# Reordered opening and layer joints, and a DRAM scratch copy of the second layer's MLP weights, in an 8-core decoder trunk

## The diff under test

1. Opening. The q projection of the first step now stands before the norms of the second block of rows, and the k projection and the first v and g units behind them. The two Sin activations of each block of the position table are a unit of their own (`tsin`), placed later than the DVE work, and sine and cosine have an angle buffer each (`ta0`, `ta1`).
2. Joints. The indexer's scores start later in the stage ahead of the first pair (0.75 for 0.45); the stated need of that stage is 28 for 12, and 14 is added to that of the last stage. Six units of MLP 0's last part on half B come before the end of the merged part; twelve units of MLP 1 on half A are kept back until after it.
3. Casts. The second layer's MLP weights are cast once into DRAM scratch, 16 transfers laid into the stages of the sparse layer on half A; both halves of MLP 1 read the bf16 copy. The semaphores of the casts are shared by two groups each.

```diff
 def retention_units(first_loads):
-    out = [("ret0",)] + first_norms(0)
-    out += proj_units(0) + vg(0) + first_norms(1)
+    Q = proj_units(0)
+    out = [("ret0",)] + first_norms(0) + Q[:2] + [("tsin", 0)] + first_norms(1) + Q[2:3] + Q[3:] + vg(0)
...
         if 2 <= s < 10:
-            out.append(("cw", s - 2))
+            out.append(("cw", 0, s - 2, 0))
+            out.append(("cw", 0, s - 2, 1))
...
+        if s < 3:
+            C = C[:2] + [("tsin", s + 1)] + C[2:]
...
-        streams = [(u, lo, 1.0) for u, lo in ((X, 0.0 if m >= 0 else 0.45), (B, 0.0), (C, 0.12)) if u]
+        streams = [(u, lo, 1.0) for u, lo in ((X, 0.0 if m >= 0 else 0.75), (B, 0.0), (C, 0.12)) if u]
         if m < 0:
-            need += 12.0
+            need += 28.0
+        elif m == npair:
+            need += 14.0
...
     D0 = [(sparse_proj(0, True), 75.0)] + [(u, nd) for u, nd in sparse_stages(0)]
+    if CAST1:
+        for g in range(NG):
+            i = (0, 0, 1, 2, 3, 3, 4, 5)[g]
+            lo = (0.1, 0.55, 0.1, 0.2, 0.1, 0.55, 0.2, 0.1)[g]
+            D0[i] = (merge((D0[i][0], 0.0, 1.0), ([("cw", 1, g, 0), ("cw", 1, g, 1)], lo, lo + 0.4)), D0[i][1])
...
-    P.add("dp1")
-    P.extend([("ht", 1, 0, i) for i in range(4)])
+    P.extend([("ht", 1, 0, i) for i in range(4)] + m0b_t[:6] + [("dp1",)])
+    m0b_t = m0b_t[6:]
...
-    P.extend(deal(m1a[6:], D1))
+    held = len(m1a) - 12
+    P.extend(deal(m1a[6:held], D1))
     P.add("dend")
     P.extend([("ht", 1, 1, i) for i in range(5, HT)] + [("xm", 1, 1, t) for t in range(HT)])
-    P.extend(m1a_t + m1b + m1b_t)
+    P.extend(m1a[held:] + m1a_t + m1b + m1b_t)
...
             for i in range(2):
-                if tb or i:
-                    dve.wait_ge(sem["tab_a"], 2 * tb + i)
-                chained("tab_d", dve.tensor_scalar(out=b["ta"], in0=b["posf"][:, sl], scalar1=b["inv"][:, 0:1],
+                if tb:
+                    dve.wait_ge(sem["tab_a"], 2 * tb - 1 + i)
+                chained("tab_d", dve.tensor_scalar(out=b["ta%d" % i], in0=b["posf"], scalar1=b["inv"][:, 0:1],
                                                    scalar2=(math.pi / 2 if i else 0.0), op0=ALU.mult, op1=ALU.add))
-                reduce_angle("tab_d", b["ta"], b["tki"], b["tkf"])
+                reduce_angle("tab_d", b["ta%d" % i], b["tki"], b["tkf"])
...
-            if k < 2:
-                pool.wait_ge(sem["cw%d" % g], 32)
-                pool.dma_start(out=b[("wu%d", "wd%d")[isdn] % slot], in_=(X.cwu, X.cwd)[isdn][g]
+            if k < 2 or CAST1:
+                pool.wait_ge(sem["%s%d" % (("cw", "cx")[k // 2], g // 2)], 64)
+                pool.dma_start(out=b[("wu%d", "wd%d")[isdn] % slot], in_=X.cw[(k // 2, g, isdn)]
                                ).then_inc(sem["ws%d" % slot], 16)
```

More of the change, by code:

```diff
@@ L48 @@
 LAG = 3
+CAST1 = True
 class Plan:
@@ L110, in bc_last @@
     return ap2d.unsqueeze(2).to_broadcast([ap2d.shape[0], ap2d.shape[1], m])
-SEMS = """cw0 cw1 cw2 cw3 cw4 cw5 cw6 cw7 c_id c_mem c_pos0 c_pos1 c_pos2 c_pos3 c_inv c_dec c_gate c_gain0 c_gain1 c_gain2 c_gain3 c_inva c_invi c_gq c_gk c_gki
+SEMS = """cw0 cw1 cw2 cw3 cx0 cx1 cx2 cx3 c_id c_mem c_pos0 c_pos1 c_pos2 c_pos3 c_inv c_dec c_gate c_gain0 c_gain1 c_gain2 c_gain3 c_inva c_invi c_gq c_gk c_gki
 tab_d tab_a ld_x0 ld_x1 ld_x2 ld_x3 nrm_a nrm_p nrm_d nrm_t nrm_h nst0 nst1
@@ L553, in place @@
     at(62 * K, "tm0 tm1 tm2 tm3", [128, 512], F32)
-    at(70 * K, "ta", [128, 512], F32)
+    at(70 * K, "ta0", [128, 512], F32)
+    at(148 * K, "ta1", [128, 512], F32)
     at(72 * K, "tki", [128, 512], I32)
@@ L565, in place @@
     at(138 * K, "posi", [128, S], I32)
-    at(146 * K, "posf", [128, S], F32)
+    at(146 * K, "posf", [128, 512], F32)
     at(146 * K, "oT0 oT1", [128, 16, 128], BF16)
@@ L875, in act_program @@
     for kind, n, key in P.units:
-        if kind == "tab":
+        if kind == "tsin":
             tb = key[0]
@@ L879, in act_program @@
                 act.wait_ge(sem["tab_d"], 15 * tb + 8 + 7 * i)
-                act.activation(out=b[nm][:, tb * 512:(tb + 1) * 512], in_=b["ta"],
+                act.activation(out=b[nm][:, tb * 512:(tb + 1) * 512], in_=b["ta%d" % i],
                                func=AF.Sin).then_inc(sem["tab_a"], 1)
@@ L1057, in dve_program @@
                 dve.wait_ge(sem["c_inv"], 16)
-            chained("tab_d", dve.tensor_copy(out=b["posf"][:, sl], in_=b["posi"][:, sl]))
+            chained("tab_d", dve.tensor_copy(out=b["posf"], in_=b["posi"][:, sl]))
             for i in range(2):
-                if tb or i:
-                    dve.wait_ge(sem["tab_a"], 2 * tb + i)
-                chained("tab_d", dve.tensor_scalar(out=b["ta"], in0=b["posf"][:, sl], scalar1=b["inv"][:, 0:1],
+                if tb:
+                    dve.wait_ge(sem["tab_a"], 2 * tb - 1 + i)
+                chained("tab_d", dve.tensor_scalar(out=b["ta%d" % i], in0=b["posf"], scalar1=b["inv"][:, 0:1],
                                                    scalar2=(math.pi / 2 if i else 0.0), op0=ALU.mult, op1=ALU.add))
-                reduce_angle("tab_d", b["ta"], b["tki"], b["tkf"])
+                reduce_angle("tab_d", b["ta%d" % i], b["tki"], b["tkf"])
         elif kind == "n1":
@@ L1366, in pool_program @@
         elif kind == "cw":
[L1367 to L1371, removed]
+            l, g, isdn = key
+            if isdn:
+                src = I["mlp_w_down"][l][g * FG:(g + 1) * FG, :].rearrange("(j p) n -> p j n", p=128)
+            else:
+                src = I["mlp_w_up"][l][:, g * FG:(g + 1) * FG].rearrange("(k p) f -> p k f", p=128)
+            pool.dma_start(out=X.cw[(l, g, isdn)], in_=src).then_inc(sem["%s%d" % (("cw", "cx")[l], g // 2)], 16)
         elif kind == "wor4":
@@ L1551, in sp_program @@
                 sp.wait_ge(sem["tab_d"], 60)
+                sp.wait_ge(sem["tab_a"], 8)
             sp.dma_start_transpose(out=b["oT%d" % (t % 2)], in_=X.og[rows(t), :]
@@ L1771, in build @@
         X.hn = {w: dt("hn_" + w, [S, D], BF16, kind="Internal").ap() for w in ("m0", "dsa", "m1")}
-        X.cwu = [dt("cwu%d" % g, [128, KT, FG], BF16, kind="Internal").ap() for g in range(NG)]
-        X.cwd = [dt("cwd%d" % g, [128, NJ, D], BF16, kind="Internal").ap() for g in range(NG)]
+        X.cw = {(l, g, i): dt("cw%d%d%d" % (l, g, i), ([128, KT, FG], [128, NJ, D])[i], BF16, kind="Internal").ap()
+                for l in range(2) for g in range(NG) for i in range(2)}
         X.qd = dt("qd", [S, QKR], BF16, kind="Internal").ap()
```

## The program it belongs to

```python
def sq_relu_mlp(h, w_up, w_down):
    return jnp.square(jax.nn.relu(h @ w_up)) @ w_down

for i in range(DEPTH):                       # DEPTH = 2
    h = rmsnorm(x, attn_norm[i])
    j = i // N_MIXERS
    if i % N_MIXERS == 0:                    # retention: rope(q), rope(k), 4 heads,
        x = x + retention(h, ret_w_in[j], ret_out_norm[j], ret_w_out[j], positions)
    else:                                    # indexer scores -> top 256 -> masked attention
        x = x + sparse_attention(h, dsa_w_in[j], dsa_q_norm[j], dsa_k_norm[j],
                                 dsa_kidx_norm[j], dsa_w_out[j], positions)
    h = rmsnorm(x, mlp_norm[i])
    x = x + sq_relu_mlp(h, mlp_w_up[i], mlp_w_down[i])
```

## Baseline

| | before |
|---|---|
| time, median of 3 runs (lowest to highest) | 2560.12 us (2549.26 to 2782.11) |
| profiled execution: its time, its span | 2559.14 us, 2557.6 us |
| spans of the 8 cores | 2523.4 to 2557.6 us |
| PE busy, share of the span | 2078.5 us, 81% |
| DVE, POOL, ACT busy | 54%, 41%, 37% |
| granted TensorE clock, mean by core | 0.912 to 0.919 |
| chain that ended last: PE, DVE, issue, DMA | 57%, 12%, 9%, 9% |
| DMA moved; software queue, hardware queue | 264.52 MB; 26.5%, 21.1% of 16 engines' span |
| issue to landing, median: `cwu` and `cwd` written by casts | 31.9 and 40.7 us |
| issue to landing, median: SBUF from `cwu`, `cwd` | 6.5 and 5.6 us |
| issue to landing, median: SBUF from `mlp_w_up`, `mlp_w_down` | 9.3 and 9.2 us |

### One profiled run, no edit

The page is one execution under the profiler, slowest core; times in us unless marked ns, Lnnn a source line. Parts: engine busy times, 40 slices in busy tenths (PEclk is TensorE's granted clock), DMA queues, the critical chain, the costliest instruction groups (busy, mean ns, idle before and its releaser), DMA issues.

```text
span 2557.6 us, 38534 instructions; the slowest of 8 cores (2523.4 to 2557.6 us)
## 1 busy us (share of the span) xinstructions
PE 2078.5 (81%) x9136; PEld 863.6 (34%) x9136; DVE 1375.2 (54%) x2300; ACT 949.3 (37%) x1866; POOL 1042.0 (41%) x1171
## 2 busy tenths in 40 slices
PE   3679898799899996978897657687786885688999
PEld 1334343344334432422333223222232332233444
DVE  3554444344327853657767235679877675403344
ACT  2444444323211122524456424315354656651111
POOL 2335454323223333765452106777655550002432
PEclk8789999999999997988898888898897997898999
DMA  7448986544962744252122756523223130318552
GB/s 161 95 62 108 127 121 80 99 124 132 220 180 78 187 131 164 84 131 77 58 87 74 134 166 171 109 46 53 49 50 66 38 57 21 69 55 196 106 84 84
DMA packets 255119, 264.52 MB, mean 103 GB/s; under 512 B 146880, under 2 KB 204608, under 8 KB 250688
## 3 DMA queue, kind: packets, MB, share of 16 engines
q0 software_dynamic: 73440, 113.55, 26.5%
q1 hardware_dynamic: 181472, 148.52, 21.1%
HBM read 243.18 MB, written 82.31 MB: 127 GB/s over the span
## 4 chain that ended last, share of the span: by engine, by line
PE 57%; DVE 12%; issue 9%; DMA 9%; ACT 6%; POOL 4%; SPq 2%; DVEq 1%; ACTq 0%; POOLq 0%
PE ps L802 14%; PE ps L813 13%; PE ps L750 6%; PE ps L790 4%; PE ps L729 3%; PE ps L824 3%; DMA og_ret<-arena 3%; PE ps L867 3%; PE ps L856 2%; PE ps L844 2%; PE ps L847 2%; PE ps L858 2%; PE ps L837 2%; DVE arena L1142 2%; ACT arena L1010 2%
## 5 line engine op out<-in xcount | busy, mean ns | idle before, releaser
L813 PE MATMUL ps<-arena 128*128 128x512 bf16 x2048 | 504.2, 396 | 91.2 <-DVE arena L1142 45.1
L802 PE MATMUL ps<-arena 128*128 128x512 bf16 x2048 | 479.4, 389 | 42.8 <-DMA arena<-hn_m 23.4
L1142 DVE TENSOR_TENSOR arena<-arena,ps 128x512 f32<-128x512 f32 x512 | 338.3, 682 | 226.8 <-PE ps L813 217.5
L1439 POOL TENSOR_TENSOR arena<-arena 128x512 bf16<-128x512 f32 x256 | 271.9, 1066 | 402.7 <-ACT arena L944 389.6
L1493 POOL TENSOR_TENSOR arena<-arena 128x512 f32<-128x512 f32 (+3 forms) x280 | 309.6, 1106 | 249.9 <-DVE arena L1225 232.6
L944 ACT ACTIVATE arena<-ps 128x512 f32<-128x512 f32 x256 | 151.6, 595 | 577.9 <-PE ps L802 547.7
L813 PEld LDWEIGHTS ps<-arena 128*128 128x128 bf16 x2048 | 196.9, 100 | 352.0 <-issue 150.1
L802 PEld LDWEIGHTS ps<-arena 128*128 128x128 bf16 x2048 | 198.8, 100 | 297.8 <-issue 81.2
L750 PE MATMUL ps<-arena 128*128 128x512 bf16 x1024 | 247.7, 392 | 25.9 <-ACT arena L909 16.1
L1022 ACT ACTIVATE arena<-ps 128x512 bf16<-128x512 f32 x272 | 155.5, 593 | 154.7 <-PE ps L847 154.0
L1225 DVE TENSOR_SCALAR arena<-ps,arena 128x512 f32<-128x512 f32 (+3 forms) x280 | 181.7, 664 | 51.5 <-PE ps L837 29.3
(11 more groups left out here) (119 smaller groups left out, 2600.4 us busy)
## 6 DMA issues: line engine op xcount, KB each, us to landing
xs<-arena SPq DMA_DIRECT2D x48, 512.0 KB, 3.1
arena<-xs SPq DMA_DIRECT2D x48, 512.0 KB, 7.2
arena<-x SPq DMA_DIRECT2D x32, 512.0 KB, 4.8
arena<-cwu POOLq DMA_DIRECT2D x16, 1024.0 KB, 6.5
arena<-cwd POOLq DMA_DIRECT2D x16, 1024.0 KB, 5.6
arena<-mlp_w_up POOLq DMA_DIRECT2D x16, 1024.0 KB, 9.3
arena<-mlp_w_down POOLq DMA_DIRECT2D x16, 1024.0 KB, 9.2
arena<-ret_w_in POOLq DMA_DIRECT2D x8, 1024.0 KB, 26.1
```

The source lines that it names most:

```text
L802: ins = pe.matmul(out=ps[bk][:], lhsT=wup[:, kk, j * 128:(j + 1) * 128], rhs=hT[:, kk, tb * 512:(tb + 1) * 512], start=(kk == 0), stop=(kk ...
L813: ins = pe.matmul(out=ps[bk][:], lhsT=b["uT"][:, j, t * 128:(t + 1) * 128], rhs=wdn[:, j, half * 512:(half + 1) * 512], start=(j == 0), st ...
L1142: dve.tensor_tensor(out=xs, in0=xs, in1=ps[X.bank[(kind, n)][0]][:], op=ALU.add).then_inc(sem["dn_d"], 1)
L1439: pool.tensor_tensor(out=b["uT"][:, j, tb * 512:(tb + 1) * 512], in0=r, in1=r, op=ALU.mult).then_inc(sem["up_p"], 1)
```

## Expected

PE was taken as busy for 81% of the span, so only its idle time could be won: 12 + 25 + 10 + 10 - 20 = 37 us off 2560, giving 2523 us, with a range of 2480 to 2562 us.

## On the chip

Change in run time: +0.43%.

The changed kernel takes 2567.07 us in the median (2553.63 to 2813.61, 19 runs), the kernel before 2560.12 us (2549.26 to 2782.11, 19 runs). The ratio is 1.0043, with a 95% interval of 1.0022 to 1.0064: slower by a little, where faster was forecast. The ratios here leave out executions in which one die ran at a lower clock; those make the high ends of the ranges.

The account below looks back on a forecast made before the run.

Parts of the forecast that it names:

- PE's waits for normed rows: Opening: PE waited 28.7 us for DVE's normed rows before transposing; rope work behind the second block's norms wins some 12 us.
- the idle stretches at the joints: 1420 to 1560 and 2120 to 2190 us: of roughly 88 us idle on PE, moved MLP matmuls win 25.
- the two waits for the indexer's queries: PE's two waits for the indexer's queries, 38.9 us in all: 10 us more to be won.
- 62 idle us: PE from 1420 to 1560 us: busy 42.99 and 34.95 us of 70 each, so about 62 us idle.
- A cost of 20 us in half A: Casts share GpSimd's queue with first-layer weight loads, and mask transposes meet more traffic: 20 us lost.
- a gain of 10 us behind it: MLP 1's loads without float32: the 12.4 us of down-weight waits go, about 10 us won; nothing on half B.
- The waits for mask transposes: Attention already waited 34.9 us on mask transposes, which meet more traffic from the casts; part of the 20 us cost.
- A way to the other side: Weight loads behind casts land late, eight groups stall PE 8 us more than charged, joints only move idle time: about 2585 us.

## Review

### Why the prediction was wrong

**The opening.** It was priced at 12 us out of PE's waits for normed rows. It brought 24 us: with the opening alone the kernel takes 0.9906 (0.9887 to 0.9925) of before. The direction was right, the size half, and the source another: those waits grew from 28.7 to 33.8 us. What went were 28 us of waits of the projection matmuls in the first 200 us, 16.1 for ScalarE's copies out of PSUM and 12.1 for `ret_w_in`, while 13 us of new ones came. On the median core 16 us are won by the last transpose of the first norms; the rest isn't traced to one place.

**The joints: the step that failed.** The step was that MLP matmuls are moved into the idle stretches at the joints, which was to bring 25 us, and 10 more from the two waits for the indexer's queries. The joints cost 17 us instead: the kernel with the opening and casts but the old joints takes 0.9975 (0.9954 to 0.9997) of before, the whole change 1.0043 (1.0022 to 1.0064). Four things were missed.
- The matmuls didn't go where the forecast had them. Where it counted 62 idle us, at the joint between the halves, PE made 302 weight loads before, one for each matmul, and 295 after, and 62.2 us are idle still; from 2120 to 2190 us it is 184 and 167. The 14 added to the need of a half's last stage change nothing, since the plan gives that stage 0.0 us of MLP matmuls with the old value and with the new. What the new needs do is to raise the share of the stage at the start of half A, the one ahead of the first pair of row blocks, from 18.5 to 35.6 us by the plan's own prices, and to take as much from the others.
- The stage that got the matmuls had 7.4 us idle and received 14.6 us of work; the stages that gave them got no shorter, as PE there waits for other engines. In the longest of them its waits for DVE went from 18.2 to 28.5 us. Putting the old needs back, and nothing else, starts half B 13.0 us earlier, and takes away 15.7 of the 17.0 us that the joints cost between the first projections of the two halves. In half B the raised need gives some of it back: from its first projection to its last attention output the change takes 730.2 us, with the old needs 737.4 (mean of the cores, one execution each).
- The pause for the indexer's queries at the start of half A stands at a barrier, and the added MLP units come behind it in PE's order, so they can't cover it. It went from 15.8 us with the opening alone to 20.2 us with the joints added. The other one, in half B, is 23.9 us on the slowest core, for 22.0 before.
- The twelve units kept back until after half B's sparse layer, which runs mixed with MLP 1 on half A, take 20.8 us behind the last attention output and give 12.3 back in the stage that they left.

**The casts.** A cost of 20 us in half A and a gain of 10 us behind it were forecast. Half A lost 22.6 us with casts added to the opening alone, and 6.8 us came back from there to the end; timed, their net cost is 18 us, where 10 were forecast. PE's waits for the second layer's down weights did go: on the mean of the cores they were 10.7 us before and none with the opening and the casts; in the change 4.1 us of waits for its copy are there again, behind the last attention output. The stretch between the first scores and the first attention went from 53.2 to 64.4 us on core 0 with the same 193 matmuls, as the DMA share went from 0.53 to 1.07. That GpSimd's queue order was the cause is not borne out: plain copies with the same number of bytes, issued by ScalarE, cost 17.6 us between the first projections of the two halves, where the casts cost 16.2, and still made PE wait for weights. The waits for mask transposes, which the forecast also saw at risk, hardly moved: 17.5 us before and 16.5 in the change on the mean of the cores in that stage.

**The outcome's main cause** is thus twofold, and both parts act in the mixed stage of half A, the casts a little ahead of it too: 18 us for the casts' DMA traffic and 17 us for MLP matmuls moved to a stage that had no room for them, against the opening's 24 us. That makes 11 us more; the ratio 1.0043 is 11 us of 2560. The two costs are measured one behind the other, so the sum has to come out; each alone is uncertain by some 7 us (an estimate from the intervals). A way to the other side was named in the forecast (late weight loads, joints that only move their idle time), at 2585 us, but given too little weight. Its own terms, 35 us less from the joints and 8 us more for the casts, add up to 2566 us and not to 2585; 8 us for each of eight groups would make 2622.

### What to carry to other kernels

When a weight in a scheduler is changed, print what each stage gets before and after: here one of the two raised needs moved nothing (0.0 us with either value), and the other moved 17 us of work to a place that the forecast had not priced. Before filler work is moved into an idle stretch, price where it comes from: if the stage that gives it is set by another engine, it gets no shorter, and the move is paid in full as soon as the receiving gap is full. Check too on which side of the barrier the filler lands in the in-order list, because a wait that is booked under another name hasn't gone. A mean DMA share of 0.16 doesn't mean that 16 bulk copies are free: in the sub-stretch where the next stage's small transfers and weight loads fall due they drove the share to 1.07. A change that mixes one gain and two losses is only seen for what it is when its parts are run apart.

### What the runs showed of the hardware

In these runs bulk DRAM-to-DRAM transfers slowed small transfers that were in another queue. The transposes of `qd` into SBUF, issued by SyncE, took in the median 4.8 us from issue to landing around the first scores of half A in the kernel with the opening alone, 18.5 us with GpSimd's casts beside them, and 25.5 us with ScalarE's plain copies (core 0, a stretch of 70 to 80 us each). The rows of that stretch, for the opening alone, then with the casts and with the copies:

```profile
arena<-qd SPq DMA_TRANSPOSE x8, 4.8
```

```profile
cw<-mlp_w_up POOLq DMA_DIRECT2D x2, 1024.0 KB, 22.2
...
arena<-qd SPq DMA_TRANSPOSE x8, 18.5
```

```profile
cf<-mlp_w_up ACTq DMA_DIRECT2D x1, 1536.0 KB, 40.4
...
arena<-qd SPq DMA_TRANSPOSE x7, 25.5
```
